# Activation order and spare buffers in a planned eight-core decoder trunk

## The chip, the cores and the metric

The kernel runs on the 8 cores of one Trainium2 chip, with no traffic between the cores: each core takes one of the 8 prompt sequences (2048 tokens) and 16 of the 128 sample sequences (8 tokens each), 2176 columns in all. The metric is the device time of the slowest core, in microseconds (us).

## The reference

One inference step of a four-layer trunk with 1024 channels. Each layer does, with plain residual adds:

```python
z = rmsnorm(h, g_mix) @ w_in           # columns split into xa, gate_b, gate_c, u, v, c_in
y_a = gate_b * dwconv3(gate_c * xa)                          # group A, 384 channels
y_b = gelu(u) * (W_s[h] @ layernorm(gelu(v)) + b_s[h])       # group B, causal in chunks of 128
y_c = silu(layernorm(dwconv31(glu(c_in)) + bias))            # group C, 256 channels
h += concat(rmsnorm(y_a), rmsnorm(y_b), rmsnorm(y_c)) @ w_out
f = rmsnorm(h);  h += (silu(f @ w_gate) * (f @ w_up)) @ w_down   # 2816 wide
h += sigmoid(rmsnorm(h) @ w_ple_gate) * (p[i] @ w_ple_proj)
```

After the last layer comes a final RMSNorm. The outputs are h for both groups and the new convolution and chunk states.

## The kernel before

**Tiles.** H holds the residual stream with channels on partitions (8 chunks of 128) and all 2176 columns, in f32, for the whole run. The columns are cut into three thirds of two blocks each (768, 768 and 640 columns; a block has 384 or 256). A task is one third in one layer, so there are 12 tasks. Task k first runs `mixer(k)` (norm, input projection, groups A, B and C, the group norms, output projection O, and the norm for the feed-forward), then `ffn(k)` (22 gate/up units GU, the down projection FD, and the per-layer embedding PLE at its end).

**Stages.** In stage k the mixer of task k and the feed-forward of task k-1 are interleaved. Every matmul group has a planned position: the mixer's run from k to k+0.7, O lies near k+0.855 (`OSTART`), the feed-forward's run from k to k+1, so PLE is the last work of a stage. The norm for `mixer(k)` may begin when O of task k-1 has written the last chunk of H (`after`, line 514), that is, while PLE of task k-2 still runs.

**The planner.** `Plan.order` (lines 191 to 296) builds the program: a list scheduler with modelled durations that fixes the order of instructions on every engine when the kernel is built. On the chip each engine then works through its list and waits on semaphores. TensorE takes the ready group of lowest planned position that can get its buffers. ScalarE (ACT) takes, whenever it is free in the model, the ready operation with the lowest `ready + cls`, plus 1.5 if the operation needs an activation table other than the loaded one (line 225). VectorE (DVE) goes by `ready + cls`, GpSimd (POOL) by class and position. All ACT operations had cls 0.

**ACT's work.** Evictions read a PSUM bank, apply a function and write to a buffer: silu of the gates (line 859), tanh of the PLE gates (904), of group C's gates (614), a copy in group A (763), gelu in group B (663, 691). Squares (`sums`, line 463) write SQ, from which TensorE makes column sums with a matrix of ones (467). `rstd` (lines 476 and 478) turns a sum into a reciprocal root by Ln and Exp, which share a table that is neither silu's and tanh's nor gelu's. DVE then scales H into the bf16 operand NRM (484), 8 chunks a block.

**Buffers.** PSUM has 8 banks. A PLE unit takes two banks and one TMP buffer: tanh on ACT (904), a multiply on DVE (906) and an add into H on POOL (908), after which the TMP buffer is free. A GU unit takes two banks and one TMP buffer (859, then 861 on DVE); a group A unit takes three banks and two. There are 5 TMP buffers of 384 f32 columns, handed out in turn, and 3 SQ buffers.

Of the kernel before, what the change touches and what calls it, by code (L numbers as in the profile page):

```python
# [10 lines left out]
AF = mybir.ActivationFunctionType  # L11
# [13 lines left out]
FSW = 8 * 256  # L25
MSW = 8 * 384
PIECES = ((0, 8), (8, 8), (16, 6))
POOLS = {"ps": 8, "tmp": 5, "rf": 2, "rm": 2, "sq": 3, "vg": 2, "f": 4, "m": 2}
MIX_TILES = 198
FFN_TILES = 616  # L30
MSTART = 0.0
# [266 lines left out]
def build_program():  # L298
# [32 lines left out]
    with es:  # L331
# [5 lines left out]
        Y = sb("Y", [128, 8, TW], F32)  # L337
# [48 lines left out]
        def act(fn, n, reads=(), writes=(), tab=None, **k):  # L386
            one("act", fn, 0.17 + 0.00086 * n, reads, writes, tab=tab, **k)
# [26 lines left out]
        def bank(v, n, o=0):  # L414
            return PS[:, v.i, o:o + n]
# [36 lines left out]
            return (lambda: bank(out_v, n), [(lambda kc=kc: wv()[:, kc, col:col + w], lambda kc=kc: nrm(buf, kc, b, n),  # L452
                                              [sk, ("N", buf, kc, b)]) for kc in range(ks)], [out_v])

        def sums(chunks, n, src, keys, after=(), copy=False):

            bk = Val("ps")
            groups = [chunks[i:i + 2] for i in range(0, len(chunks), 2)]
            nch, idx = len(chunks), 0
            for gi, g in enumerate(groups):  # L460
                sq = Val("sq")
                w = len(g)
                act(lambda e, sq=sq, c=g[0], w=w: e.activation(SQ[:, sq.i, 0:w, 0:n], src(c, w), AF.Copy if copy else AF.Square),  # L463
                    n * w, [keys(c) for c in g], [sq], alloc=[sq], after=after)
                ops = []
                for k in range(w):
                    ops.append((lambda e, sq=sq, k=k, a=(idx == 0), z=(idx == nch - 1): e.matmul(  # L467
                        bank(bk, n), ONES[:], SQ[:, sq.i, k, 0:n], start=a, stop=z), [sq, ("ONES",)], [bk], [], None, 1))
                    idx += 1
                P.add("pe", ops, w * n * COL, pos=cur[0].pos() - 0.02, alloc=[bk] if gi == 0 else [])  # L470
                cur[0].w += w * n * COL
            return bk
# [11 lines left out]
                dve(lambda e, c=c: e.scalar_tensor_tensor(dst(c), src(c, 1), gcol(c), rbt(rb, n), ALU.mult, ALU.mult),  # L484
                    n, [keys(c), rb, ("VEC",)], [dstkeys(c)], cls=cls)

        def hnorm(task, b, goff, kind, after=(), final=False):

            l, t = divmod(task, NT)
            g0, n, _ = THIRDS[t][b]  # L490
            buf = task % 2

            def src(c, w):
                return H[:, c, g0:g0 + n] if w == 1 else H[:, c:c + w, g0:g0 + n]

            def keys(c):
                return ("H", t, c, b)
            bk = sums(list(range(8)), n, src, keys, after)
            rb = rstd(bk, n, 1.0 / D, kind)
            if final:  # L500
                scaled(rb, list(range(8)), n, src, keys, lambda c: VEC[:, DEPTH * NVL + c:DEPTH * NVL + c + 1],
                       lambda c: src(c, 1), keys, 0.0)
            else:
                scaled(rb, list(range(8)), n, src, keys, lambda c: vcol(l, goff, c),
                       lambda c: nrm(buf, c, b, n), lambda c: ("N", buf, c, b), 1.0)


        def mixer(task):
# [4 lines left out]
            nb = len(blocks)  # L513
            after = [("H", (task - 1) % NT, 7, 1)] if task > 1 else []
            for b in range(nb):
                hnorm(task, b, 0, "rm", after)
            if t == 0:
                dma(CW[:], cw[l], 32000, writes=[("CW",)])
                dma(LNB[:], lnb[l], 393000, writes=[("LNB",)])
# [89 lines left out]
            def c_unit(j, b, sk, wv):  # L609
                g0, n, segs = blocks[b]  # L610
                bv, bg_, ti = Val("ps"), Val("ps"), Val("tmp")
                pe([proj(bg_, wv, sk, 128, 128, buf, b, n)], 8 * n * COL, alloc=[bg_, bv, ti])
                pe([proj(bv, wv, sk, 0, 128, buf, b, n)], 8 * n * COL)
                act(lambda e: e.activation(TMP[:, ti.i, 0:n], bank(bg_, n), AF.Tanh, scale=0.5), n, [], [bg_, ti], tab="silu")
                for (o, w, kind) in segs:
                    pc = b * BW + o if not lastt else b * 256 + o
                    gc = 31 + pc if kind == "P" else GS0 + 496
                    dve(lambda e, o=o, w=w, gc=gc: e.scalar_tensor_tensor(
                        GB[:, j, gc:gc + w], TMP[:, ti.i, o:o + w], 1.0, bank(bv, w, o), ALU.add, ALU.mult),
                        w, [ti], [bv, ("G", j, b)], fence=[("Gsh", j), ("Gsz", j)] if kind == "P" and not lastt else [])  # L620
                    out = None
                    if lastt and b == nb - 1 and kind == "P":
                        out = (256 + 30 * j, o + w - 30, 30)
                    if kind == "S":
                        out = (128 * j, o, w)
                    if out is not None:
                        d0, s0, m = out
                        dve(lambda e, d0=d0, s0=s0, m=m: e.scalar_tensor_tensor(
                            TMP[:, gf.i, d0:d0 + m], TMP[:, ti.i, s0:s0 + m], 1.0, bank(bv, m, s0), ALU.add, ALU.mult),
                            m, [ti], [bv, gf], alloc=[gf] if gfn[0] == 0 else [])  # L630
                        gfn[0] += 1
# [19 lines left out]
            def v_unit(i, skv, wvv):  # L651
                b, o, kind = vtiles[i]
                bk, vg = Val("ps"), Val("vg")
                out_row = lastt and (kind == "S" or i == nvt - 2)
                pe([(lambda: bank(bk, 384), [(lambda kc=kc: NRM[:, buf, kc, b * BW + o:b * BW + o + 128], lambda kc=kc: wvv()[:, kc, :],
                                              [skv, ("N", buf, kc, b)]) for kc in range(8)], [bk])], 8 * 384 * COL, alloc=[bk, vg])

                def g():
                    return VG[:, vg.i, :]

                def s(a, z):
                    return BST[:, vg.i, a:z]
                act(lambda e: e.activation(g(), bank(bk, 384), AF.Gelu), 384, [], [bk, vg], tab="gelu")
                P.add("dve", [(lambda e: e.bn_stats(s(0, 6), g()), [], [vg], [], None, 1),
                              (lambda e: e.bn_aggr(s(6, 8), s(0, 6)), [], [vg], [], None, 1)], 0.75, pos=cur[0].pos())
                P.add("act", [(lambda e: e.activation(s(7, 8), s(7, 8), AF.Ln, bias=EPSC[:, 0:1]), [("EPSC",)], [vg], [], None, 1),
                              (lambda e: e.activation(s(7, 8), s(7, 8), AF.Exp, scale=-0.5), [], [vg], [], None, 1)],
                      0.5, pos=cur[0].pos(), tab="lnexp")
                one("dve", lambda e: e.tensor_scalar(g(), g(), s(6, 7), s(7, 8), ALU.subtract, ALU.mult), 0.52, [], [vg])
                pool(lambda e: e.tensor_tensor(g(), g(), LNB[:, 0, :], ALU.mult), 384, [("LNB",)], [vg])  # L670
                if out_row:
                    pool(lambda e: e.tensor_tensor(g(), g(), LNB[:, 1, :], ALU.add), 384, [("LNB",)], [vg])
                    pool(lambda e: e.tensor_copy(VN[:, i, :], g()), 300, [vg], [("VN", i)])
                    late((nvs_o if kind == "S" else nvp_o)[l], g, 196000, [vg])
                else:
                    pool(lambda e: e.tensor_tensor(VN[:, i, :], g(), LNB[:, 1, :], ALU.add), 384, [("LNB",), vg], [("VN", i)])
# [10 lines left out]
            for b, (g0, n, segs) in enumerate(blocks):  # L687
                for j in range(3):
                    bk = Val("ps")
                    pe([proj(bk, wvu, sku, j * 128, 128, buf, b, n)], 8 * n * COL, alloc=[bk])  # L690
                    act(lambda e, bk=bk, j=j, b=b, n=n: e.activation(Y[:, 3 + j, b * BW:b * BW + n], bank(bk, n), AF.Gelu),
                        n, [], [bk, ("Y", 3 + j, b)], tab="gelu", fence=xkeys(1))

            def lnc(b):
                g0, n, segs = blocks[b]
# [60 lines left out]
            def a_unit(j, b, ska, wva):  # L756
# [3 lines left out]
                pe([proj(bx, wva, ska, 0, 128, buf, b, n)], 8 * n * COL, alloc=[bx, bc, bb, ti, t2])  # L760
                pe([proj(bc, wva, ska, 128, 128, buf, b, n)], 8 * n * COL)
                pe([proj(bb, wva, ska, 256, 128, buf, b, n)], 8 * n * COL)
                act(lambda e: e.activation(TMP[:, ti.i, 0:n], bank(bx, n), AF.Copy), n, [], [bx, ti])  # L763
                for (o, w, kind) in segs:
                    pc = b * BW + o if not lastt else b * 256 + o
                    if kind == "P":
# [79 lines left out]
        def ffn(task):  # L846
# [4 lines left out]
            for pc, (j0, nj) in enumerate(PIECES):  # L851
                last = pc == len(PIECES) - 1
                for jl in range(nj):
                    sk, wv = FW.take("GU", l)
                    for b, (g0, n, segs) in enumerate(blocks):
# [1 line left out]
                        pe([proj(bg_, wv, sk, 0, 128, buf, b, n)], 8 * n * COL, alloc=[bg_, bu, ti])  # L857
                        pe([proj(bu, wv, sk, 128, 128, buf, b, n)], 8 * n * COL)
                        act(lambda e, bg_=bg_, ti=ti, n=n: e.activation(TMP[:, ti.i, 0:n], bank(bg_, n), AF.Silu),  # L859
                            n, [], [bg_, ti], tab="silu")  # L860
                        dve(lambda e, bu=bu, ti=ti, jl=jl, b=b, n=n: e.tensor_tensor(  # L861
                            ACTB[:, jl, b * BW:b * BW + n], TMP[:, ti.i, 0:n], bank(bu, n), ALU.mult),
                            n, [ti], [bu, ("AB", jl, b)])
# [31 lines left out]
            def ple(sk, wv, skp, wvp, mp, b):  # L895
                g0, n, segs = blocks[b]
                for mi in range(2):
# [4 lines left out]
                                                      lambda kc=kc: ACTB[:, 6 + kc, b * BW:b * BW + n],  # L902
                                                      [skp, ("AB", 6 + kc, b)]) for kc in range(2)], [bp])], 2 * n * COL)
                    act(lambda e, bg_=bg_, ti=ti: e.activation(TMP[:, ti.i, 0:n], bank(bg_, n), AF.Tanh, scale=0.5),  # L904
                        n, [], [bg_, ti], tab="silu")
                    dve(lambda e, bp=bp, ti=ti: e.scalar_tensor_tensor(TMP[:, ti.i, 0:n], TMP[:, ti.i, 0:n], 1.0, bank(bp, n), ALU.add, ALU.mult),  # L906
                        n, [], [bp, ti])
                    pool(lambda e, ti=ti, m=m: e.tensor_tensor(H[:, m, g0:g0 + n], TMP[:, ti.i, 0:n], H[:, m, g0:g0 + n], ALU.add),  # L908
# [174 lines left out]
```

How the kernel before makes its waits and increments, by code:

```python
        def emit(e, name):  # L965
            for (wl, fn, semname, inc) in S.ops[name]:
                for (s, v) in wl:
                    e.wait_ge(SEM[s], v)
                ins = fn(e)
                if inc:
                    ins.then_inc(SEM[semname], inc)
# [17 lines left out]
        @block.sync  # L989
        def _(e):
            emit(e, "sp")
            for (s, v) in finals:
                if v:
                    e.wait_ge(SEM[s], v)
```

## Time and profile before

| | us |
|---|---|
| median of 3 runs (3464.09 to 3618.89) | 3466.6 |
| profiled execution, its own time | 3477.2 |
| its span, slowest core (7) | 3475.7 |
| spans of the 8 cores | 3436.3 to 3475.7 |
| busy on core 7: TensorE, DVE, ACT, POOL | 3350.1, 1686.1, 1652.5, 759.7 |

The span runs from the first to the last instruction of a core; the profiled execution's own time has 1.5 us around it. An engine's busy time is the sum of its instructions' time; the rest of the span is idle, and the trace says which event ended each idle stretch. The granted clock is the share of TensorE's full clock of 2.4 GHz that it was given in a stretch (0.5 is the lower level, 1.2 GHz); over the whole span it was 0.979 on core 7 and 0.989 on core 0.

### The profile page before, as it was taken

The page shows a single profiled execution, that of the slowest core. Times are in us where ns is not written, and L with a number is a line of the kernel's source. Part 1 is how long each engine was busy: PE and PEld are TensorE (multiplying, and loading weights), DVE is VectorE, ACT ScalarE, POOL GpSimd, SP SyncE. Part 2 cuts the span into 40 slices and gives each one's busy share as a digit, 9 for nine tenths or more (in the row PEclk, how much of TensorE's full clock was granted, in tenths as well). Part 3 has the DMA queues.
Part 4 walks back from the last instruction along what each step waited for, and adds up shares of the span by engine and source line. Part 5 has one row for each costly group of instructions (what it writes and reads, how often), then busy time and mean ns, then how long its engine had stood idle before and what let it go on. Part 6 is the DMA issues. An engine that isn't in the chain of part 4 may idle for free.

```text
span 3475.7 us, 66045 instructions; the slowest of 8 cores (3436.3 to 3475.7 us)
## 1 busy us (share of the span) xinstructions
PE 3350.1 (96%) x22856; PEld 2080.7 (60%) x22856; DVE 1686.1 (49%) x3321; ACT 1652.5 (48%) x2523; POOL 759.7 (22%) x1172
## 2 busy tenths in 40 slices
PE   4899999999999999999999999999999999999998
PEld 2455556666655556666665555665666555566675
DVE  2634554554553454454454356355445445635634
ACT  3553555346346354345544635535436544563513
POOL 1120121222122113123112212221311311221212
PEclk9899999999999999999999999999999999999999
DMA  7375566666656547666666554765765656666585
GB/s 176 64 148 100 88 127 110 96 115 112 106 101 117 98 81 137 108 98 121 105 108 116 91 101 83 139 106 94 132 110 96 114 95 102 120 133 103 97 145 107
DMA packets 149267, 381.98 MB, mean 110 GB/s; under 512 B 20816, under 2 KB 73168, under 8 KB 148944
## 3 DMA queue, kind: packets, MB, share of 16 engines
q0 software_dynamic: 92864, 330.28, 56.4%
q1 hardware_dynamic: 56080, 47.47, 4.7%
q8 instruction: 193, 3.16, 0.4%
q14 instruction: 130, 1.06, 0.1%
HBM read 673.71 MB, written 12.78 MB: 198 GB/s over the span
## 4 chain that ended last, share of the span: by engine, by line
PE 93%; ACT 3%; DMA 2%; DVE 1%; issue 1%; SPq 0%; POOL 0%; DVEq 0%; ACTq 0%; POOLq 0%
PE PS L408 87%; PE PS L467 3%; PE PS L592 2%; DMA H<-xin 1%; ACT SQ L463 1%; DVE NRM L484 1%; PE PS L734 1%; ACT L476 1%; ACT RB L476 0%; DMA Y<-GB 0%; ACT TMP L904 0%; ACT L904 0%; DMA FSLOT<-w_ffn 0%; ACT RB L478 0%; DVE H L484 0%
## 5 line engine op out<-in xcount | busy, mean ns | idle before, releaser
L408 PE MATMUL PS<-NRM,FSLOT 128*128 128x384 bf16 (+1 forms) x9984 | 1661.8, 321 | 20.6 <-ACT TMP L904 8.9
L408 PEld LDWEIGHTS PS<-NRM,FSLOT 128*128 128x128 bf16 x9984 | 981.2, 99 | 602.1 <-issue 40.6
L408 PE MATMUL PS<-NRM,MSLOT 128*128 128x384 bf16 (+1 forms) x4608 | 809.9, 323 | 7.7 <-DVE NRM L484 7.3
L408 PE MATMUL PS<-ACTB,FSLOT 128*128 128x384 bf16 (+1 forms) x4608 | 779.6, 318 | 0.0
L408 PEld LDWEIGHTS PS<-NRM,MSLOT 128*128 128x128 bf16 x4608 | 457.3, 99 | 283.5 <-issue 18.0
L400 POOL DMA_DIRECT2D FSLOT<-w_ffn x468 | 254.9, 545 | 1608.2 <-PE PS L408 1375.7
L408 PEld LDWEIGHTS PS<-ACTB,FSLOT 128*128 128x128 bf16 x4608 | 447.2, 98 | 259.9 <-issue 6.0
L861 DVE TENSOR_TENSOR ACTB<-TMP,PS 128x384 bf16<-128x384 f32 (+1 forms) x528 | 276.5, 530 | 623.3 <-PE PS L408 562.4
L859 ACT ACTIVATE TMP<-PS 128x384 f32<-128x384 f32 (+1 forms) x528 | 242.7, 472 | 651.7 <-PE PS L408 597.6
L880 DVE TENSOR_TENSOR H<-H,PS 128x384 f32<-128x384 f32 (+1 forms) x576 | 305.8, 531 | 351.8 <-PE PS L408 341.9
L484 DVE SCALAR_TENSOR_TENSOR NRM<-H,VEC,RB 128x384 bf16<-128x384 f32 (+1 forms) x576 | 348.9, 672 | 79.0 <-ACT RB L478 63.2
L463 ACT ACTIVATE SQ<-H 128x768 bf16<-128x768 f32 (+1 forms) x312 | 241.2, 801 | 303.6 <-DVE H L835 130.9
L467 PE MATMUL PS<-SQ,ONES 128*128 128x384 bf16 (+1 forms) x912 | 205.7, 323 | 79.2 <-ACT SQ L463 42.2
L908 POOL TENSOR_TENSOR H<-TMP,H 128x384 f32<-128x384 f32 (+1 forms) x192 | 183.9, 972 | 303.5 <-DVE TMP L906 286.8
L763 ACT ACTIVATE TMP<-PS 128x384 f32<-128x384 f32 (+1 forms) x72 | 34.0, 472 | 360.1 <-PE PS L408 318.2
L467 PEld LDWEIGHTS PS<-SQ,ONES 128*128 128x128 bf16 x912 | 86.5, 99 | 148.7 <-issue 100.4
L859 ACT ACT_TABLE_LOAD x122 | 156.5, 1283 | 32.5 <-PE PS L408 29.9
L835 DVE TENSOR_TENSOR H<-H,PS 128x384 f32<-128x384 f32 (+1 forms) x192 | 100.0, 529 | 146.7 <-PE PS L408 143.1
L400 POOL DMA_DIRECT2D MSLOT<-w_mix x120 | 65.4, 545 | 416.6 <-PE PS L408 255.0
L463 ACT ACTIVATE SQ<-Y 128x768 bf16<-128x768 f32 (+2 forms) x168 | 115.6, 714 | 62.4 <-PE PS L467 45.9
L484 DVE SCALAR_TENSOR_TENSOR NRM<-Y,VEC,RB 128x384 bf16<-128x384 f32 (+1 forms) x192 | 102.7, 594 | 71.0 <-ACT RB L478 70.3
L476 ACT ACT_TABLE_LOAD x89 | 114.2, 1283 | 24.6 <-PE PS L467 23.5
(83 smaller groups left out, 1948.7 us busy)
## 6 DMA issues: line engine op xcount, KB each, us to landing
FSLOT<-w_ffn POOLq DMA_DIRECT2D x420, 512.0 KB, 6.9
MSLOT<-w_mix POOLq DMA_DIRECT2D x84, 768.0 KB, 8.8
MSLOT<-w_mix POOLq DMA_DIRECT2D x36, 512.0 KB, 5.2
FSLOT<-w_ffn POOLq DMA_DIRECT2D x48, 384.0 KB, 4.5
Y<-GB SPq DMA_DIRECT2D x128, 103.0 KB, 7.6
H<-xin SPq DMA_DIRECT2D x10, 768.0 KB, 16.9
y<-H SPq DMA_DIRECT2D x10, 768.0 KB, 13.5
Y<-GB SPq DMA_DIRECT2D x32, 144.0 KB, 7.6
```

Source lines behind the costliest of these rows:

```text
L400: return P.add("pool", [(lambda e: e.dma_start(out=out_f(), in_=in_), list(reads), list(writes), list(fence), sem, 16)], 0.6, pos=cur[0].p ...
L408: ops.append((lambda e, out_f=out_f, l_=l_, r_=r_, i=i, n=len(pairs): e.matmul(out_f(), l_(), r_(), start=(i == 0), stop=(i == n - 1)), li ...
L463: act(lambda e, sq=sq, c=g[0], w=w: e.activation(SQ[:, sq.i, 0:w, 0:n], src(c, w), AF.Copy if copy else AF.Square), n * w, [keys(c) for c ...
L467: ops.append((lambda e, sq=sq, k=k, a=(idx == 0), z=(idx == nch - 1): e.matmul(bank(bk, n), ONES[:], SQ[:, sq.i, k, 0:n], start=a, stop=z) ...
L476: P.add("act", [(lambda e: e.activation(rbt(rb, n), bank(bk, n), AF.Ln, bias=EPSC[:, 0:1], scale=inv_n), [("EPSC",)], [bk, rb], [], None, ...
L484: dve(lambda e, c=c: e.scalar_tensor_tensor(dst(c), src(c, 1), gcol(c), rbt(rb, n), ALU.mult, ALU.mult), n, [keys(c), rb, ("VEC",)], [dstk ...
L592: ops.append((lambda e, o=o, w=w, kind=kind, q=q, g=g, z=z: e.matmul(PS[32 * g:32 * g + 32, bk.i, o:o + w], WD[:, j * 32 + q * 4 + g, :], ...
L835: dve(lambda e, bk=bk, m=m, g0=g0, n=n: e.tensor_tensor(H[:, m, g0:g0 + n], H[:, m, g0:g0 + n], bank(bk, n), ALU.add), n, [], [bk, ("H", t ...
L859: act(lambda e, bg_=bg_, ti=ti, n=n: e.activation(TMP[:, ti.i, 0:n], bank(bg_, n), AF.Silu), n, [], [bg_, ti], tab="silu")
L861: dve(lambda e, bu=bu, ti=ti, jl=jl, b=b, n=n: e.tensor_tensor(ACTB[:, jl, b * BW:b * BW + n], TMP[:, ti.i, 0:n], bank(bu, n), ALU.mult), ...
L880: dve(lambda e, bk=bk, m=m: e.tensor_tensor(H[:, m, g0:g0 + n], H[:, m, g0:g0 + n], bank(bk, n), ALU.add), n, [], [bk, ("H", t, m, b)])
L908: pool(lambda e, ti=ti, m=m: e.tensor_tensor(H[:, m, g0:g0 + n], TMP[:, ti.i, 0:n], H[:, m, g0:g0 + n], ALU.add), n, [ti], [("H", t, m, b)])
```

## The change

Two constants enter the planner's ACT key. Evictions get cls -3, so in the plan they stand as if they had become ready 3 us earlier; the squares of the norm for `mixer(k)`, k > 0, get cls +8. Other squares, the Ln and Exp pairs, the convolution's eviction (599) and the layer norm's steps keep 0. The TMP pool grows from 5 to 7 buffers. No instruction's work changes; the planner makes a new order from the new keys.

```diff
-POOLS = {"ps": 8, "tmp": 5, "rf": 2, "rm": 2, "sq": 3, "vg": 2, "f": 4, "m": 2}
+POOLS = {"ps": 8, "tmp": 7, "rf": 2, "rm": 2, "sq": 3, "vg": 2, "f": 4, "m": 2}
+CLS_IN = 8.0
+CLS_EV = -3.0
 ...
-        def sums(chunks, n, src, keys, after=(), copy=False):
+        def sums(chunks, n, src, keys, after=(), copy=False, cls=0.0):
 ...
-                    n * w, [keys(c) for c in g], [sq], alloc=[sq], after=after)
+                    n * w, [keys(c) for c in g], [sq], alloc=[sq], after=after, cls=cls)
 ...
-        def hnorm(task, b, goff, kind, after=(), final=False):
+        def hnorm(task, b, goff, kind, after=(), final=False, cls=0.0):
 ...
-            bk = sums(list(range(8)), n, src, keys, after)
+            bk = sums(list(range(8)), n, src, keys, after, cls=cls)
 ...
-                hnorm(task, b, 0, "rm", after)
+                hnorm(task, b, 0, "rm", after, cls=CLS_IN if task else 0.0)
 ...
-                            n, [], [bg_, ti], tab="silu")
+                            n, [], [bg_, ti], tab="silu", cls=CLS_EV)
```

The last edit is line 859; lines 614, 663, 691, 763 and 904 get `cls=CLS_EV` in the same way.

## Rows read from the trace of the kernel before

**Rows 1.** Page, part 1: busy us (share of the span) and instructions of each engine.

```profile
PE 3350.1 (96%) x22856; PEld 2080.7 (60%) x22856; DVE 1686.1 (49%) x3321; ACT 1652.5 (48%) x2523; POOL 759.7 (22%) x1172
```

**Rows 2.** Stretches, core 7: length, busy (instructions) by engine, granted clock, DMA share, GB/s.

```profile
0.00:165.00 165.00, 103.93 (x646) 53.91 (x647) 74.68 (x150) 72.53 (x116) 28.23 (x58) 0.90 0.59 123
165.00:3420.00 3255.00, 3207.56 (x21955) 2001.09 (x21953) 1583.09 (x3111) 1552.71 (x2363) 715.35 (x1093) 0.98 0.62 109
3420.00:3476.00 56.00, 38.57 (x259) 25.66 (x257) 28.31 (x61) 27.22 (x44) 16.10 (x21) 0.88 0.45 100
```

**Rows 3.** TensorE's waits, 160 to 3420 us: us in total, times, longest us.

```profile
PE PS L467 <- ACT TMP L904: 19.3, 10, 3.6
PE PS L467 <- ACT SQ L463: 11.2, 22, 1.5
PE PS L408 <- ACT TMP L904: 8.9, 9, 1.3
PE PS L408 <- DVE TMP L906: 4.5, 5, 1.1
PE PS L408 <- ACT TMP L859: 4.1, 3, 1.4
```

**Rows 4.** Timeline of ACT near 445 us: start, us, instructions, idle before and releaser.

```profile
442.39 3.37 ACT L463 ACTIVATE SQ<-H 128x512 bf16<-128x512 f32 x5 [0.62 <-PE PS L467]
445.78 1.28 ACT L904 ACT_TABLE_LOAD   x1
447.07 0.87 ACT L904 ACTIVATE TMP<-PS 128x384 f32<-128x384 f32 x2
```

**Rows 5.** Timeline of TensorE, the same place.

```profile
447.71 1.48 PE L467 MATMUL PS<-SQ,ONES 128*128 128x384 bf16 x6 [3.62 <-ACT TMP L904]
```

**Rows 6.** Timeline of ACT, 722 to 731 us.

```profile
722.36 3.04 ACT L463 ACTIVATE SQ<-H 128x768 bf16<-128x768 f32 x4
725.43 1.28 ACT L904 ACT_TABLE_LOAD   x1
...
727.11 3.03 ACT L463 ACTIVATE SQ<-H 128x768 bf16<-128x768 f32 x4
730.04 0.48 ACT L904 ACTIVATE TMP<-PS 128x384 f32<-128x384 f32 x1
```

**Rows 7.** Timeline of TensorE, 730 to 754 us.

```profile
730.66 1.14 PE L467 MATMUL PS<-SQ,ONES 128*128 128x384 bf16 x6 [1.20 <-ACT TMP L904]
...
748.85 4.85 PE L408 MATMUL PS<-NRM,FSLOT 128*128 128x256 bf16 x32
```

**Rows 8.** Stretches after five long waits, the first and the last; columns as in rows 2.

```profile
448.00:453.00 5.00, 5.00 (x23) 2.57 (x21) 2.11 (x5) 4.48 (x8) 2.63 (x4) 0.66 0.00 0
...
2141.00:2147.00 6.00, 6.00 (x29) 3.17 (x28) 3.11 (x5) 5.76 (x9) 3.52 (x4) 0.72 0.21 25
```

**Rows 9.** ACT's waits for POOL's add in PLE, 160 to 3420 us; columns as in rows 3.

```profile
ACT TMP L904 <- POOL H L908: 15.4, 8, 2.8
...
ACT TMP L859 <- POOL H L908: 8.0, 7, 2.7
```

**Rows 10.** The first 160 us: two of TensorE's waits, columns as in rows 3.

```profile
PE PS L467 <- ACT SQ L463: 27.8, 7, 11.6
...
PE PS L408 <- ACT RB L476: 2.7, 1, 2.7
```

**Rows 11.** Timeline of ACT, the first task: squares of the second task's norm.

```profile
87.66 3.77 ACT L463 ACTIVATE SQ<-H 128x768 bf16<-128x768 f32 x5
```

**Rows 12.** Groups on ACT, whole span: count, busy us, mean ns, idle before.

```profile
L476 ACT ACT_TABLE_LOAD x89 | 114.2, 1283 | 24.6 <-PE PS L467 23.5
L476 ACT ACTIVATE RB<-PS,EPSC 128x384 f32<-128x384 f32 x125 | 71.9, 575 | 11.4 <-PE PS L467 6.9 <-DVE Y L715 3.0 <-DVE NRM L484 0.6
```

**Rows 13.** Timeline of DVE, 733 to 758 us.

```profile
733.14 4.32 DVE L484 SCALAR_TENSOR_TENSOR NRM<-H,VEC,RB 128x384 bf16<-128x384 f32 x8 [1.96 <-ACT RB L478]
...
749.75 7.68 DVE L484 SCALAR_TENSOR_TENSOR NRM<-H,VEC,RB 128x384 bf16<-128x384 f32 x8
757.36 0.54 DVE L906 SCALAR_TENSOR_TENSOR TMP<-TMP,PS 128x384 f32<-128x384 f32 x1
```

More of the change, by code:

```diff
@@ L613, in c_unit @@
                 pe([proj(bv, wv, sk, 0, 128, buf, b, n)], 8 * n * COL)
-                act(lambda e: e.activation(TMP[:, ti.i, 0:n], bank(bg_, n), AF.Tanh, scale=0.5), n, [], [bg_, ti], tab="silu")
+                act(lambda e: e.activation(TMP[:, ti.i, 0:n], bank(bg_, n), AF.Tanh, scale=0.5), n, [], [bg_, ti], tab="silu", cls=CLS_EV)
                 for (o, w, kind) in segs:
@@ L662, in s @@
                     return BST[:, vg.i, a:z]
-                act(lambda e: e.activation(g(), bank(bk, 384), AF.Gelu), 384, [], [bk, vg], tab="gelu")
+                act(lambda e: e.activation(g(), bank(bk, 384), AF.Gelu), 384, [], [bk, vg], tab="gelu", cls=CLS_EV)
                 P.add("dve", [(lambda e: e.bn_stats(s(0, 6), g()), [], [vg], [], None, 1),
@@ L691, in mixer @@
                     act(lambda e, bk=bk, j=j, b=b, n=n: e.activation(Y[:, 3 + j, b * BW:b * BW + n], bank(bk, n), AF.Gelu),
-                        n, [], [bk, ("Y", 3 + j, b)], tab="gelu", fence=xkeys(1))
+                        n, [], [bk, ("Y", 3 + j, b)], tab="gelu", cls=CLS_EV, fence=xkeys(1))
             def lnc(b):
@@ L762, in a_unit @@
                 pe([proj(bb, wva, ska, 256, 128, buf, b, n)], 8 * n * COL)
-                act(lambda e: e.activation(TMP[:, ti.i, 0:n], bank(bx, n), AF.Copy), n, [], [bx, ti])
+                act(lambda e: e.activation(TMP[:, ti.i, 0:n], bank(bx, n), AF.Copy), n, [], [bx, ti], cls=CLS_EV)
                 for (o, w, kind) in segs:
@@ L904, in ple @@
                     act(lambda e, bg_=bg_, ti=ti: e.activation(TMP[:, ti.i, 0:n], bank(bg_, n), AF.Tanh, scale=0.5),
-                        n, [], [bg_, ti], tab="silu")
+                        n, [], [bg_, ti], tab="silu", cls=CLS_EV)
                     dve(lambda e, bp=bp, ti=ti: e.scalar_tensor_tensor(TMP[:, ti.i, 0:n], TMP[:, ti.i, 0:n], 1.0, bank(bp, n), ALU.add, ALU.mult),
```

## The prediction

> **What bounds the kernel now.** I began with the page's busy times. TensorE is busy for 96% of the span, ACT and DVE for less than half [rows 1]. No order on ACT can make the matmuls shorter, so what the change can win is TensorE's idle time, and the next question is where that lies. The stretches answer it [rows 2]. In the first 165 us TensorE is idle for 165 - 103.9 = 61 us, in the last 56 us for 17, and in the 3255 us between for only 47.4. The start is mostly loads of H and the first task's chain with no feed-forward to fill it. The middle is where evictions and squares compete.
>
> TensorE's waits in the middle name the culprits [rows 3]. They sum to 19.3 + 11.2 + 8.9 + 4.5 + 4.1 = 48.0 us, all of the idle time, and all of it ends on ACT or on the DVE step right behind ACT. 28.2 us of it waits for tanh, PLE's eviction.
>
> The timelines show how. Near 443 us ACT runs five squares of the next mixer's norm in 3.37 us, then a table load of 1.28, then two tanh that had been waiting [rows 4]; TensorE, with no free bank, stands still for 3.62 us [rows 5]. Near 722 us it is eight squares in two lots, most of them of that norm, 3.04 and 3.03 us, with a tanh between [rows 6], and again TensorE waits [rows 7]. These squares become ready all at once, when O writes the last chunk of H. Nothing needs them soon: until 748.85, when the feed-forward's first GU matmul starts, TensorE still has PLE to do [rows 7], and from then on it has GU. So ACT is jammed for some 20 us at each of ten stage ends, and what is urgent stands behind what is not.
>
> After five of these waits the granted clock falls. The first such stretch has a mean of 0.66 over 5 us and the last 0.72 over 6 us [rows 8], so part of each ran at the lower level of 1.2 GHz. Each had TensorE idle for some us before it. By these two rows one fall costs 0.34 x 5 = 1.7 us, and five cost 8.5.
>
> **The change part by part.**
>
> *Evictions at -3, next-norm squares at +8.* In the plan a tanh that is ready up to 11 us after those squares now goes first. What it can still meet is the operation ACT has begun: a square of 0.67 to 0.76 us (3.37/5 and 3.03/4 [rows 4, 6]), half of it on average, some 0.4. The table load of 1.28 us was there before. 19 waits for tanh: 28.2 - 19 x 0.4 = 20.6 us saved. The three waits for silu (859) go the same way: 4.1 - 1.2 = 2.9 saved. Bounds: all 32.3, or nothing.
>
> *TensorE's waits for squares*, 11.2 us in 22. Some come from the same jams; others belong to group norms (cls 0), which evictions now overtake. I take half as saved, 5.6. Bounds: from 11.2 saved to 11.2 added, as much again being the only row for it.
>
> *DVE's step in PLE* (906), 4.5 us: it is late because tanh is late. I take 3 saved. Against it: DVE does 8 scalings in a row for a norm, 4.32 to 7.68 us, and 906 stands behind them [rows 13]; the next mixer's scalings now come some 8 us later. Bounds: 4.5 saved to 4.5 added.
>
> *Clock.* If the waits of 3 us and more go, so do most falls: 7 of 8.5 saved, bounds 0 to 8.5.
>
> *Two more TMP buffers.* ACT waited 15.4 + 8.0 = 23.4 us for buffers that POOL's add in PLE still held, or for that add itself [rows 9]. ACT has room for that outside the jams; inside, it is part of the tanh waits already counted. So 0 more, with GU now able to run seven deep in place of five while DVE is busy with scalings.
>
> *The moved squares themselves.* Eight for each of eleven tasks, 3 to 7 us of ACT, and behind them TensorE's sums, Ln and Exp, 16 scalings and the mixer's first projections, all up to 8 us later. On TensorE the plan puts PLE and then GU into their place; that cover is gone only if the feed-forward's own norm is late as well (rival 2). POOL's queue sees no new operation; its weight loads wait for TensorE's groups, whose sum is unchanged. SP's queue gets the shifted copies of group C as much later as group C starts. 0, bounds in rival 2.
>
> *New waits* from a wholly new order: between 0 and the 48.0 that the old plan left; I take 5, by the row of small waits that it is nearest to (L408 on DVE 906).
>
> *The first task.* ACT does five squares of the second task's norm, 3.77 us [rows 11], while TensorE waits for the first task's sums; of the 27.8 + 2.7 us of waits there [rows 10] most is DMA and latency. I take 0, bounds 8 either way (twice those 3.77).
>
> Sum: 20.6 + 2.9 + 5.6 + 3 + 7 - 5 = 34.1, say 34 us, of the profiled execution's 3477.2: 3443. That execution stood 10.6 us above the median, so the median to expect is 3466.6 - 34 = 3432.
>
> **A rule that speaks against it.** In the trace a change of table is one row of 1.28 us and the next operation follows 0.01 us later [rows 4]. The Trainium skill's page "ScalarE: Activation LUTs" says, in "Table sets: the hidden batching unit", to do all activations of one set before going to the next, and in "What ACT_TABLE_LOAD costs" it puts a change at about 2.66 us, half of it a drain. The rows show its 1283 ns for the load and no drain. By 2.66 us every forced change would cost twice as much, and rival 2 below would be reached with about half the delays.
>
> **The rivals.**
>
> *1. Waits only move.* The old plan was also made by a scheduler that models ACT, and it kept the middle to 47 idle us of 3255; the new one is a different packing, not a proof of fewer gaps. For it: group norms, Ln/Exp pairs and the convolution's eviction now stand behind evictions all through a stage, and a convolution's eviction frees a bank too. Against it: the waits recur at the same ten places and for one cause. Time: saved 0 to 15, so 3452 to 3467; at the middle 3459.
>
> *2. Slower: the feed-forward's norm comes too late.* Its place is the end of each stage. Today the scaling of that norm ends at 733.14 + 4.32 = 737.5, and GU starts at 748.85 [rows 7, 13]: 11.4 us of slack. Between the group sums and this point lie two rounds of squares and Ln/Exp, four ACT steps, each of which must now let an eviction and perhaps a table load pass: 0.49 + 1.28 = 1.8 us a time, 7 us in all, and 14 if two evictions pass each time with their own load. From 11.4 us of delay on, TensorE runs out of PLE and every further us counts at ten stage ends. At 15 us that is 3.6 x 10 = 36 us, with part of the saving kept: 3466.6 - 20 + 36 = 3483. For it: Ln/Exp pairs already need 89 table loads for the 125 wide and the narrow pairs together [rows 12], and with evictions at -3 fewer pairs share one. Against it: ACT is idle for half the time, and takes whatever is ready when idle, whatever its class.
>
> *3. More than forecast.* All 48.0 us go, with the 8.5 of the clock and 8 in the first task: 3466.6 - 64 = 3402, or up to 10 lower if DVE's queue in the first task opens up too.
>
> *4. Nothing happens*, because the keys rarely decide: then 3467. The two jams above speak against it; its chance is in rival 1's.
>
> **How the numbers follow.** Forecast 0.62, with a range of its own from 3415 to 3448; rival 1 (with 4) 0.22; rival 2 0.08; rival 3 0.08. The likeliest is 3432. The range runs from rival 3's time, rounded to 3400, to 3472, past rival 1; it leaves out rival 2 and the far half of rival 3, and some of the unknown sizes, 0.15 to 0.2 in all. 2% of the median is 69 us, about what a measurement of this kernel can tell from no change. Faster than 3397 needs everything in rival 3 and more: 0.05. Slower than 3536 needs rival 2 at about 20 us of delay: 0.02. Within: 0.93.
>
> **What would show it.** In the changed kernel's trace TensorE's waits for line 904 in the middle should fall from 28.2 to about 8 us, and idle time between 165 us and the last task from 47 to some 20. At stage ends the squares of the next norm should stand between or after the tanh, not in lots of four or five. The falls of the clock after 440 us should be fewer than five. If rival 1 holds, the sum of waits is the same under other names; if rival 2, a wait for NRM (484) or Ln/Exp stands before the first GU matmul of each stage. The prediction is wrong if the middle's idle time does not fall, or if it falls and the time does not, which would put the loss into the matmuls' own clock.

## The result and the profile after

The changed kernel took 3439.88 us at the median of four runs (3426.65 to 3585.76), the kernel before beside it 3542.74 (3464.09 to 3878.55). In both medians stand runs in which one die fell clearly behind the other, and the ratio leaves these out. It is 0.9902, 95% interval 0.9878 to 0.9926. Of 3466.6 us that is 34 us saved (26 to 42): more than nothing by its interval, but less than the 2% that the prediction gave as the least that can be told from no change. On this chip some cores are granted less clock than the others, and they set the time, in the profiled run before and then in the one after:

```profile
core 0: 3437.2 us, clock 0.989
...
core 7: 3475.7 us, clock 0.979
```

```profile
core 0: 3392.9 us, clock 0.993
...
core 5: 3425.1 us, clock 0.981
```

Cores 0 to 3, which were not held back in either, took 3436.3 to 3446.6 us before and 3380.4 to 3393.3 after, 51.6 us less on average. On another chip, where all eight cores had 0.993 or 0.994 in the profiled run, the same kernel stood at 0.9854 of before (0.9825 to 0.9882, first experiment below): 50 us. So the change is worth about 50 us at even clocks. Why the ratio here says 34 can be estimated: if the slowest undisturbed core of the kernel before took 3446.6 us in its two fastest runs too, these (3464.09 and 3466.6) were held back by some 16 and 19 us; the two fastest of the changed kernel were held back by 32 and 34 (3425.1 and 3428.6 for 3393.3 and 3394.6 on the slowest undisturbed core).

The profile after, of the slowest core, now core 5 (line numbers are two higher than before: 904 is 906, 859 is 861, 484 is 486). The page's busy times, to be read against [rows 1]:

```profile
PE 3336.4 (97%) x22856; PEld 2080.2 (61%) x22856; DVE 1665.1 (49%) x3321; ACT 1718.6 (50%) x2572; POOL 761.3 (22%) x1172
```

ACT is busier by 66 us, with 49 more instructions, all table loads (508 in place of 459, at 1283 ns). TensorE's stretches, columns as in [rows 2]:

```profile
0.00:165.00 165.00, 103.17 (x638) 53.67 (x639) 74.85 (x149) 75.31 (x118) 28.80 (x58) 0.88 0.57 120
165.00:3370.00 3205.00, 3196.16 (x21964) 2001.95 (x21962) 1562.18 (x3112) 1616.13 (x2410) 716.41 (x1093) 0.99 0.64 111
3370.00:3426.00 56.00, 37.08 (x258) 24.62 (x256) 28.05 (x60) 27.17 (x44) 16.12 (x21) 0.88 0.45 99
```

Idle in the middle is 3205 - 3196.2 = 8.8 us, where it was 47.4 [rows 2]. The start (61.8 for 61.1) and the end (18.0 for 17.1, without the 0.9 and 0.3 us by which the last stretch runs past the span) are nearly as they were. Of the span's 50.6 us (3475.7 to 3425.1), 38.6 are this; TensorE's own busy time fell by 13.7 (3350.1 to 3336.4), most of which is the clock and is taken up below; start and end gave back 1.7. TensorE's waits, 160 to 3370 us, columns as in [rows 3]:

```profile
PE PS L469 <- ACT TMP L861: 3.3, 3, 1.1
PE PS L469 <- ACT SQ L465: 3.1, 6, 1.5
PE PS L594 <- DMA Y<-GB: 2.1, 1, 2.1
PE PS L410 <- DVE NRM L486: 0.6, 3, 0.2
PE PS L410 <- DMA FSLOT<-w_ffn: 0.4, 1, 0.4
```

Both rows for tanh, 28.2 us in [rows 3], are gone altogether, and on none of the other seven cores does TensorE wait for tanh in the middle. The timeline of ACT at the stage end that [rows 6] shows:

```profile
719.58 1.28 ACT L906 ACT_TABLE_LOAD   x1
720.87 1.25 ACT L906 ACTIVATE TMP<-PS 128x384 f32<-128x384 f32 x3
722.65 0.49 ACT L906 ACTIVATE TMP<-PS 128x384 f32<-128x384 f32 x1 [0.52 <-PE PS L410]
723.03 1.57 ACT L465 ACTIVATE SQ<-H 128x768 bf16<-128x768 f32 x2
724.60 0.49 ACT L906 ACTIVATE TMP<-PS 128x384 f32<-128x384 f32 x1
724.99 0.84 ACT L465 ACTIVATE SQ<-H 128x768 bf16<-128x768 f32 x1
726.11 0.49 ACT L906 ACTIVATE TMP<-PS 128x384 f32<-128x384 f32 x1 [0.29 <-DVE TMP L908]
727.68 0.49 ACT L906 ACTIVATE TMP<-PS 128x384 f32<-128x384 f32 x1 [1.08 <-POOL H L910]
730.73 1.63 ACT L465 ACTIVATE SQ<-H 128x768 bf16<-128x768 f32 x2 [2.55 <-PE PS L469]
```

The squares of the next norm come one or two at a time between tanh, and ACT has idle time here again. In [rows 6] it did eight in two lots, with a table load and one tanh between them.

### The profile page after: what moved, and what is told of

Read it like the earlier page. It is cut to its first block, busy times and chain, and to the rows that moved or that the text cites. A ratio compares the mean times of both kernels' runs of the same rounds, so it can differ in the third digit from the quotient of the medians.

```text
span 3425.1 us, 65863 instructions; the slowest of 8 cores (3380.4 to 3425.1 us)
## 1 busy us (share of the span) xinstructions
PE 3336.4 (97%) x22856; PEld 2080.2 (61%) x22856; DVE 1665.1 (49%) x3321; ACT 1718.6 (50%) x2572; POOL 761.3 (22%) x1172
## 4 chain that ended last, share of the span: by engine, by line
PE 92%; DMA 2%; ACT 2%; DVE 1%; issue 1%; SPq 1%; DVEq 0%; ACTq 0%; POOL 0%; POOLq 0%
PE PS L410 86%; PE PS L469 4%; PE PS L594 2%; DMA H<-xin 1%; DMA Y<-GB 1%; DVE NRM L486 1%; SPq L581 1%; ACT L478 1%; PE PS L736 1%; ACT SQ L465 1%; DMA FSLOT<-w_ffn 1%; ACT RB L478 0%; SPq L398 0%; DVE H L486 0%; ACT RB L480 0%
## 5 line engine op out<-in xcount | busy, mean ns | idle before, releaser
L486 DVE SCALAR_TENSOR_TENSOR NRM<-H,VEC,RB 128x384 bf16<-128x384 f32 (+1 forms) x576 | 330.0, 640 | 77.6 <-ACT RB L480 77.4
L469 PE MATMUL PS<-SQ,ONES 128*128 128x384 bf16 (+1 forms) x912 | 213.8, 328 | 53.4 <-ACT SQ L465 37.0
L861 ACT ACT_TABLE_LOAD x155 | 198.9, 1283 | 36.7 <-PE PS L410 34.7
L478 ACT ACT_TABLE_LOAD x107 | 137.3, 1283 | 26.9 <-PE PS L469 25.5
```

What stands on the lines that cost most here:

```text
L478: P.add("act", [(lambda e: e.activation(rbt(rb, n), bank(bk, n), AF.Ln, bias=EPSC[:, 0:1], scale=inv_n), [("EPSC",)], [bk, rb], [], None, ...
```

## The experiments

Each was timed in three rounds beside the kernel before; kernels of one chip share its runs of before. "Middle" is TensorE's idle time on core 0 from 165 us to 60 us before its last instruction; by that measure the kernel before has 45.5 and the changed kernel 12.2. A ratio is that of comparable runs, with its 95% interval.

**The changed kernel again**, with no edit.

> The changed kernel itself on the chip of the other runs, so that its parts and it stand on one footing. Jam theory: 0.985 to 0.990 of before, idle in the middle under 16 us, no granted clock at the lower level between 200 us and the last task on most cores. Rival (the falls of the clock have another cause than the waits): falls remain at the old places.

0.9854 (0.9825 to 0.9882), middle 9.4. By the trace's clock record, the lower level of 1.2 GHz came up between 200 us and the last 60 us on one core of eight, once, for 3.4 us. In the kernel before it came up 5 to 9 times on every core: on core 0 eight times, 37.5 us in all. As expected.

**One part alone.** Three kernels, from the changed one:

```diff
 e1: "tmp": 5, CLS_IN = 8.0, CLS_EV = 0.0
 e2: "tmp": 5, CLS_IN = 0.0, CLS_EV = -3.0
 e3: "tmp": 7, CLS_IN = 0.0, CLS_EV = 0.0
```

> Only the squares of the next norm go back (cls 8); evictions keep cls 0, five temporary buffers. Jam theory (squares that nobody needs soon stand before tanh at ten stage ends): most of the gain is here, TensorE's idle time from 165 us to the last task falls from 47 to 20 us or less, time 25 to 35 us under the kernel before. Rival (evictions' priority over all that ACT does is what counts): idle stays over 30 us, time within 15 us of the kernel before. Rival (buffers): idle stays over 30.

> Only the evictions go ahead (cls -3), five temporary buffers; the next norm's squares keep cls 0. Jam theory: about half of the gain, since tanh that becomes ready within 3 us of the squares passes them, later ones do not; idle in the middle 20 to 35 us, time 10 to 25 us under before. Rival (eviction priority is what counts): idle under 15 us, the whole gain of some 35 us. Rival (buffers): idle over 35.

> Only seven temporary buffers in place of five, both classes 0. Jam theory: no bank comes free earlier, idle in the middle 42 to 50 us, time within 8 us of before. Rival (buffers are what TensorE and ACT waited for, 23 us of waits for POOL's add): idle under 35 us, time 12 us or more under before.

| kernel | ratio | middle, us | table loads |
|---|---|---|---|
| e1, next norm's squares back | 0.9884 (0.9855 to 0.9912) | 19.8 | 467 |
| e2, evictions ahead | 0.9912 (0.9890 to 0.9935) | 27.7 | 490 |
| e3, seven buffers | 1.0016 (0.9995 to 1.0037) | 46.1 | 459 |

e1's waits of TensorE, 160 to 3345 us, core 0; then e2's, to 3355, core 5; the largest of each:

```profile
PE PS L469 <- ACT SQ L465: 7.2, 18, 1.4
PE PS L410 <- ACT TMP L861: 4.1, 3, 1.4
PE PS L469 <- ACT TMP L906: 3.6, 1, 3.6
```

```profile
PE PS L410 <- ACT TMP L906: 10.4, 7, 1.9
PE PS L469 <- ACT TMP L906: 6.4, 6, 1.6
PE PS L469 <- ACT SQ L465: 5.8, 14, 1.6
```

Moving the squares alone takes away all waits for tanh but one (3.6 us in place of 28.2), and brings most of the gain. Evictions' priority alone leaves 16.8 us of them in 13 waits, since by the keys a tanh that becomes ready later than 3 us after the squares still stands behind them. By the ratios e1 saved some 40 us and e2 some 30, more than the 25 to 35 and the 10 to 25 expected, which were parts of a gain of 35. Each alone gives more than half of the gain of 50 (for e2 the interval does not exclude a half), so their gains do not add up: they are two ways to clear the same jam. The intervals of e1 and e2 overlap, so by time alone their order is not shown; by the idle time in the middle it is.

e3's rows for tanh are those of the kernel before, 19.3 in 10 and 8.2 in 7. But ACT's waits for POOL's add, 15.4 + 8.0 us in [rows 9], have all but gone (160 to 3390 us, core 6):

```profile
ACT TMP L861 <- POOL H L910: 2.3, 2, 1.5
ACT TMP L906 <- POOL H L910: 0.8, 1, 0.8
```

20 us of ACT's waiting were removed and the time did not move, which is what waits off the path look like. The theory that buffers alone were what was lacking has fallen.

**Both classes, five buffers.**

```diff
-POOLS = {"ps": 8, "tmp": 7, ...
+POOLS = {"ps": 8, "tmp": 5, ...
```

> Both classes as in the change, but five temporary buffers. Jam theory: the whole gain, idle in the middle under 15 us, time within 6 us of the changed kernel. Rival (buffers): 12 us or more slower than the changed kernel, with TensorE or ACT waiting for POOL's add.

Its two comparable runs took 3403.40 and 3403.64 us, against 3444.48 to 3449.33 for the kernel before on the same chip: 0.987, with no interval. Middle 16.4, a little over the 15 expected and 4 to 7 us more than with seven buffers. So the buffers bring at most some 6 us, and only with the classes; that this is more than nothing is not shown.

**The price of a table change.** In ACT's key (line 227):

```diff
-(1.5 if nd.tab not in (None, table) else 0.0)
+(0.0 if ...)   e6
+(3.0 if ...)   e12
+(6.0 if ...)   e7
```

> The changed kernel with no penalty for a table change in ACT's key (0 in place of 1.5), so ACT should change tables more often: I guess 30 to 120 more loads, 40 to 150 us of ACT. Jam theory (ACT's sum does not matter, only what stands before an eviction at a stage end): idle in the middle under 25 us, time within 10 us of the changed kernel. Rival (batch activations by table set; each change is time on the path): slower by 30 us or more.

> The changed kernel with a penalty of 6 in place of 1.5, so ACT stays longer with one table: I guess 30 to 150 fewer loads. Jam theory: no gain, since TensorE hardly waits for ACT any more, and a loss of 0 to 15 us where an eviction or a norm's Ln and Exp wait for a table. Rival (batch by set): faster by 10 us or more.

> The changed kernel with a table penalty of 3 in place of 1.5. With 0 it made 548 table loads and lost about 30 us, with 6 it made 468 and was the same as with 1.5 (508 loads). Jam theory: 485 to 505 loads and the time of the changed kernel within 4 us. Rival (fewer loads pay, and 6 lost elsewhere what it gained): 5 us or more faster.

| penalty | table loads | ratio | middle, us |
|---|---|---|---|
| 0 (e6) | 548 | 0.9939 (0.9917 to 0.9962) | 36.4 |
| 1.5 (changed) | 508 | 0.9854 (0.9825 to 0.9882) | 9.4 to 12.2 |
| 3 (e12) | 488 | 0.9860 (0.9842 to 0.9877) | 15.7 |
| 6 (e7) | 468 | 0.9867 (0.9847 to 0.9888) | 16.9 on core 7 (changed: 11.2 to 13.7 there) |

For e6 the jam theory missed: it expected an idle middle under 25 us and the time within 10 us, and e6 had 36.4 and lost some 29 (0.9939 against 0.9854 of 3446), close to what the rival said. TensorE's waits in e6, 160 to 3370 us, core 0:

```profile
PE PS L469 <- ACT SQ L465: 13.0, 14, 1.8
PE PS L410 <- ACT TMP L861: 5.3, 14, 0.7
PE PS L410 <- DVE ACTB L863: 3.9, 4, 1.0
```

They lie mostly where the mixer's group norms, silu and Ln/Exp meet, and ACT there changes table for one operation at a time (e6, timeline of ACT):

```profile
371.56 0.51 ACT L465 ACTIVATE SQ<-Y 128x384 bf16<-128x384 f32 x1
372.08 1.28 ACT L861 ACT_TABLE_LOAD   x1
373.38 0.49 ACT L861 ACTIVATE TMP<-PS 128x384 f32<-128x384 f32 x1
373.88 1.28 ACT L478 ACT_TABLE_LOAD   x1
375.18 0.58 ACT L478 ACTIVATE RB<-PS,EPSC 128x384 f32<-128x384 f32 x1
```

So ACT's sum matters little, but loads that fall into a jam seem to: 40 more loads, 51 us of ACT at 1.28, came with 24 to 27 us more of TensorE's idle time on core 0 and 16 to 23 on the others; the other way, 20 or 40 fewer brought nothing. The key also changes the order of other operations, and no run separates the two. The Trainium skill's page "ScalarE: Activation LUTs" ("Table sets: the hidden batching unit") says to batch activations by set, by which both ways should pay. Here more loads cost time and fewer gained none, and a load followed at once by the next operation shows 1.28 us and no drain (372.08 + 1.28 = 373.36, next start 373.38).

**The feed-forward's norm set back too**, the place of rival 2.

```diff
-                hnorm(task, b, 8, "rf")
+                hnorm(task, b, 8, "rf", cls=CLS_IN)
```

> The changed kernel, with the squares of the feed-forward's own norm at the end of each mixer also set back by 8. In the changed kernel that norm is scaled 9.7 us before the first gate matmul of the feed-forward needs it, at the stage end near 736 us. If that slack is real cover: time within 6 us of the changed kernel, no wait of TensorE for NRM (line 486) above 1 us in the middle. Rival 2 of the prediction (this norm is what TensorE runs out of work for): slower by 20 us or more, with such a wait at each stage end.

0.9842 (0.9821 to 0.9863), middle 11.2. No wait for this norm (core 3, 160 to 3330 us); the row for NRM is the same 0.6 us as in the changed kernel, and these three waits are of the mixer's matmuls:

```profile
PE PS L410 <- DVE NRM L486: 0.6, 3, 0.2
```

But this does not show the slack to be real cover, since the edit hardly moved the norm. At the stage end near 736 us its second block was scaled 9.7 us before the first gate matmul on core 0, as in the changed kernel, and at the other stage ends at most some 2 us later. What the runs do show is that the change left the slack of rival 2 as it was. In the changed kernel the norm's second block was scaled by 719.67 + 5.33 = 725.0, and the first gate matmul (of the first block, so the second has a little more) came at 736.76 (DVE, then TensorE, core 5), 11.8 us later where the prediction read 11.4:

```profile
719.67 5.33 DVE L486 SCALAR_TENSOR_TENSOR NRM<-H,VEC,RB 128x384 bf16<-128x384 f32 x8 [1.25 <-ACT RB L480]
...
736.76 1.23 PE L410 MATMUL PS<-NRM,FSLOT 128*128 128x256 bf16 x8
```

**A larger step, and the last eviction.**

```diff
-CLS_IN = 8.0
+CLS_IN = 30.0                                         e10
-                    n, [("VEC",)], [bk, ("Y", 6 + j, b)])
+                    n, [("VEC",)], [bk, ("Y", 6 + j, b)], cls=CLS_EV)   e11
```

> The changed kernel with the next norm's squares set back by 30 in place of 8. Jam theory: 8 already takes them out of the way, so the same within 4 us. Rival (the mixer of the next task is now late and its later start costs something already at 8): slower by 8 us or more, with waits at the mixer's end (O, group norms).

> The changed kernel, with the convolution's eviction (line 601), the one eviction left at class 0, also at -3. If what is left of waits for banks stems from it: 2 to 6 us faster than the changed kernel. Rival: the same within 3 us, since hardly any wait of TensorE ends on line 601.

e10: 0.9843 (0.9822 to 0.9864), middle 9.8. e11: 0.9859 (0.9843 to 0.9874), middle 13.2. Both are the changed kernel within the intervals: 8 is enough, and the convolution's eviction was not what TensorE waited for. In e10 only some 80 of ACT's 2572 instructions change their place, and at the first six stage ends the next norm is scaled 1.6 to 3.4 us later against the first gate silu (core 0), so much longer delays are not tried. With e9, e10 has the lowest times (3392.7 to 3393.7 us, against 3395.65 and 3399.38 of the changed kernel on another chip), but no version is shown to beat the change.

**The start.** The first four feed-forward weight loads are held until H of the first task has landed:

```diff
 # Ring.take
+    reads=[("HL", 0, 1)] if self.kind == "f" and self.n <= POOLS["f"] else []
 # loads of xin
-    writes=[("H", k, k0 + c, b) for c in range(4)]
+    writes=[("H", k, k0 + c, b) for c in range(4)] + [("HL", k, b)]
```

> The changed kernel, with the first four feed-forward weight loads held back until the first two blocks of H have landed. What is left idle is mostly the start: about 62 of 89 us. If TensorE's first waits are for H behind 2 MB of weights that are needed only at about 175 us, H comes some 6 to 9 us earlier and the time falls by as much. Rival (the start is bound by the first task's chain, not by H's arrival): the waits move to the next step of the chain and the time is the same within 3 us.

0.9897 (0.9827 to 0.9967): not faster; its two lowest times are 3402.24 and 3405.57 us, those of the changed kernel on the same chip 3395.65 and 3399.38. TensorE, the first 65 us, core 1:

```profile
10.72 1.44 PE L470 MATMUL PS<-SQ,ONES 128*128 128x384 bf16 x4 [10.72 <-ACT SQ L466]
19.99 1.53 PE L470 MATMUL PS<-SQ,ONES 128*128 128x384 bf16 x4 [7.83 <-ACT SQ L466]
34.35 1.53 PE L470 MATMUL PS<-SQ,ONES 128*128 128x384 bf16 x4 [12.83 <-ACT SQ L466]
...
64.56 2.75 PE L595 MATMUL PS<-Y,WD 128*32 128x384 bf16 x32 [8.61 <-DMA Y<-GB]
```

The changed kernel's first sums came at 14.75 on the same core, so the first part of H is 4 us earlier; its third sums came at 38.02, here at 34.35. Then a wait of 8.61 us for group C's shifted copies takes the gain back, and idle time on this core to 165 us is 67.0 where the changed kernel had 62.1. The wait moved, as the rival had it.

## Why the prediction was right or wrong

The forecast was 34 us, to 3432, within 3400 to 3472; the first chip shows a ratio worth 34 us and a median of 3439.9. The mechanism held at every place named: the jams, the ten stage ends, the squares between tanh, start and end nearly unchanged. But that the size agrees is luck. The sum was made against the profiled execution, and there 50.6 us went; at even clocks it is 50. The sum was too small by a third, and by the estimate above the ratio of the first chip came down to it by the clock of one die. The terms, forecast against the profiles of cores 7 and 5:

- Waits for tanh, 20.6 saved of 28.2: measured 28.2. **This is the step that failed**: "what it can still meet is the operation ACT has begun", 19 times 0.4 us, 7.6 us that were to be left and of which nothing is. ACT does meet it, and more, but a late tanh was no wait of TensorE's. I charged a delay of an engine off the path in full to the path. The rows of core 0 in the changed kernel show it (TensorE, then ACT; granted clock 1.00 from 726 to 740 us):

```profile
728.54 1.46 PE L410 MATMUL PS<-NRM,FSLOT 128*128 128x384 bf16 x8
...
733.09 1.46 PE L410 MATMUL PS<-NRM,FSLOT 128*128 128x384 bf16 x8
```

```profile
730.42 1.58 ACT L465 ACTIVATE SQ<-H 128x768 bf16<-128x768 f32 x2 [2.00 <-PE PS L469]
731.90 0.47 ACT L906 ACTIVATE TMP<-PS 128x384 f32<-128x384 f32 x1
...
737.91 1.28 ACT L906 ACT_TABLE_LOAD   x1
739.20 0.49 ACT L906 ACTIVATE TMP<-PS 128x384 f32<-128x384 f32 x1
```

  These are the gate matmuls of two PLE units and their tanh. The first tanh starts 1.9 us after its matmuls ended (728.54 + 1.46 = 730.0), behind two squares, the last 4.6 us after (734.55), behind a Ln/Exp pair, a square and two table loads; from 722 to 745 us TensorE has no wait all the same, so it still had banks to go on with.
- Waits for silu, 2.9 saved of 4.1: measured 0.8 (3.3 left, in three waits). These do not stand behind the next norm's squares but between group norms and a table load, and e2, without that move, has the same 3.3.
- Waits for squares, 5.6 of 11.2: measured 8.1.
- DVE behind tanh, 3 of 4.5: measured 4.5 on core 5, but the other seven cores of the changed kernel keep 2.1 to 3.1, and core 0 had 3.3 before. Core 5 is no fair witness here, as its TensorE was granted 0.81 at this stage end (726 to 740 us).
- New waits, 5 added: 2.1 for shifted copies, with 1.0 for NRM and weights.
- Clock, 7 of 8.5: this term was too small as well. Core 7 had five falls by [rows 8], core 5 now has one. TensorE's busy time went down 13.7 with the same 22856 matmuls. Of this at most 9 can be the lower level, whose time fell from 64.5 to 46.5 us over the span; the other 5 are not explained. On core 0 it fell from 72.7 to 48.0. I read one core where falls differ from core to core (5 to 9).
- Buffers, 0: e3 confirms it. The moved squares, 0: one wait of 0.6 us for squares at a stage end (2955.64, core 5) may be theirs; e10 has none such.
- The first task, 0 with bounds of 8: measured 0.8 worse.

Rival 1 (waits only move) failed: middle idle 8.8. Rival 2 failed: its chain was not delayed, and the slack stood at 11.8 us for 11.4; what a delay past it would cost, no run shows. Rival 3 came closest for the middle and the clock; only the start gave nothing. What remains open is those 5 us of TensorE's busy time, and how far the die with less clock held the two fastest runs of before: their cores are not on record, and the figure above is an estimate.

## What to carry to other kernels

When a full engine waits for another that is half idle, look for a burst of work that became ready all at once and is needed late, and move that burst; priority for the urgent work and delay for the burst are substitutes. A delay of 2 to 5 us on the helper engine cost the full engine nothing here, as it still had banks to work into, so do not charge leftovers in full. Waits of the helper that vanish without effect (20 us here, with two more buffers) are not evidence of a gain.

## What the runs showed of the hardware

In the kernel before, TensorE's clock fell 5 to 9 times on each core between 200 us and the last 60 us, and stood at 1.2 GHz for 20.5 to 47.8 us in all. At half clock that is 10 to 24 us of work, beside 45 to 47 us of idle time. In the changed kernel, with 9 to 14 us of idle time, it fell at most once on a core.

On the first chip some cores were granted a further share, 0.81, for short stretches: core 7 for 222.5 us in 40 pieces of 4 to 8 us before, core 5 for 231.4 us after, most of it in 15 pieces of 15.1 us. Cores 0 to 3 were not, in either profiled run, nor were cores 6 and 7 after, so it did not take a whole die. One stretch of cores 5 and 0 (columns as in [rows 2]):

```profile
726.00:740.00 14.00, 14.00 (x78) 8.31 (x77) 5.33 (x9) 9.37 (x13) 10.05 (x12) 0.81 0.31 49
726.00:740.00 14.00, 14.00 (x93) 8.84 (x92) 6.84 (x13) 10.56 (x17) 10.40 (x12) 1.00 0.49 84
```

A table load on ACT took 1.28 us, and the next operation started 0.01 us after every one of the 508 loads of the changed kernel, so no drain shows behind it. With 40 more loads, and the order that came with them, TensorE stood idle for 16 to 27 us more, by core; 40 fewer gave nothing.
